# One stage reads x a group further ahead, another spreads its column sums and shares one ScalarE table, and a third moves small inverses from GpSimd to VectorE

## The edit

In the rows stage the load of group 2 is issued ahead of the loop, and the loop issues group j+3 in place of j+2. In the projection each column sum of block n−2 stands behind one item of block n (`sums_behind`); ScalarE makes the roots ahead of the next rounding of weights, and asks for one table that holds both the logarithm and the exponential; VectorE scales between its copies, and subtracts for the next weights behind the convolution. In gdn VectorE inverts both groups, the second in slots of the main loop's first iterations, and clears y; GpSimd keeps the gathers. The diff is whole:

```diff
--- before.py
+++ after.py
@@ -143,9 +143,10 @@
             load_x(1)
             for c in range(4, KC):
                 load_weights(c)
+            load_x(2)
             for j in range(NJ):
-                if j + 2 < NG:
-                    load_x(j + 2)
+                if j + 3 < NG:
+                    load_x(j + 3)
                 if j == 2:
 
                     for c in range(KC):
@@ -424,6 +425,14 @@
 
     parts = lambda n: [slice(g.start - cols[n].start, g.stop - cols[n].start) for g in blocks[n][1]]
     sums_before = {n: sum(len(blocks[m][1]) for m in normed if m < n) for n in normed}
+
+    def sums_behind(n, m):
+
+        if n - 2 not in normed:
+            return []
+        count, last = len(blocks[n - 2][1]), len(blocks[n][1]) - 1
+        return [g for g in range(count) if min(g + 1, last) == m]
+
     with Stage(nc, name) as st:
         product, copied = st.sem("product"), st.sem("copied")
         w.used = lambda n: (product, first_item[n + 1])
@@ -487,15 +496,13 @@
         def _(pe):
             pe.wait_ge(const_set, 2)
 
-            def sums(n):
-
-                for m, g in enumerate(parts(n)):
-                    k = sums_before[n] + m
-                    pe.wait_ge(squared, k + 1)
-                    if k >= 2:
-                        pe.wait_ge(logs, k - 1)
-                    pe.matmul(ss[:, k % 2, 0:g.stop - g.start], ones[:], sq[:, k % 2, 0:g.stop - g.start],
-                              start=True, stop=True).then_inc(summed, 1)
+            def sum_of(n, m):
+                k, g = sums_before[n] + m, parts(n)[m]
+                pe.wait_ge(squared, k + 1)
+                if k >= 2:
+                    pe.wait_ge(logs, k - 1)
+                pe.matmul(ss[:, k % 2, 0:g.stop - g.start], ones[:], sq[:, k % 2, 0:g.stop - g.start],
+                          start=True, stop=True).then_inc(summed, 1)
 
             for n in range(NBLK):
                 pe.wait_ge(w.ready, n + 1)
@@ -504,8 +511,8 @@
                         pe.wait_ge(copied, k - NB + 1)
                     g = items[k][1]
                     w.product(pe, acc[:, k % NB, 0:g.stop - g.start], n, xh, xl, g).then_inc(product, 1)
-                if n - 2 in normed:
-                    sums(n - 2)
+                    for m in sums_behind(n, k - first_item[n]):
+                        sum_of(n - 2, m)
 
         @block.scalar
         def _(act):
@@ -520,6 +527,7 @@
 
             def roots(n):
 
+                nc.scalar.preload_act_table_set("natural_log_exp_and_others")
                 for m, g in enumerate(parts(n)):
                     k = sums_before[n] + m
                     r = root[:, k % 2, 0:g.stop - g.start]
@@ -535,10 +543,10 @@
             for n in range(1, AHEAD):
                 w.round(act, n)
             for n in range(NBLK):
+                if n - 2 in normed:
+                    roots(n - 2)
                 if n + AHEAD < NBLK:
                     w.round(act, n + AHEAD)
-                if n - 2 in normed:
-                    roots(n - 2)
                 if n in silu:
                     y, _, _ = buffer(n)
                     if n in conv:
@@ -573,12 +581,13 @@
                 dve.tensor_tensor(to[:, at:at + g.stop - g.start], acc[:, k % NB, 0:g.stop - g.start], rstd[:, g], ALU.mult
                                   ).then_inc(copied, 1)
 
-            def scale(n):
-                y, _, _ = buffer(n)
-                for m, g in enumerate(parts(n)):
-                    k = sums_before[n] + m
+            def scale_behind(n, m):
+
+                for at in sums_behind(n, m):
+                    y, _, _ = buffer(n - 2)
+                    k, g = sums_before[n - 2] + at, parts(n - 2)[at]
                     dve.wait_ge(root_set, k + 1)
-                    dve.scalar_tensor_tensor(y[:, g], y[:, g], blocks[n][5], root[:, k % 2, 0:g.stop - g.start],
+                    dve.scalar_tensor_tensor(y[:, g], y[:, g], blocks[n - 2][5], root[:, k % 2, 0:g.stop - g.start],
                                              ALU.mult, ALU.mult).then_inc(scaled, 1)
 
             for n in range(NBLK):
@@ -588,6 +597,7 @@
                     free(n)
                     for k in ks:
                         copy(n, k, y)
+                        scale_behind(n, k - ks[0])
                     if n + AHEAD < NBLK:
                         w.subtract(dve, n + AHEAD)
                 else:
@@ -597,13 +607,12 @@
                     dve.tensor_copy(xs[:, 0:H], par[:, i, 0:H])
                     for k in ks[:-1]:
                         copy(n, k, x[:, H:])
+                        scale_behind(n, k - ks[0])
                     free(n)
                     if early:
                         dve.drain()
                         convolve(dve, [(y[:, 0:early], x[:, 0:H + early])], taps, GDN_TAPS)
                     copy(n, ks[-1], x[:, H:])
-                    if n + AHEAD < NBLK:
-                        w.subtract(dve, n + AHEAD)
                     dve.drain()
                     dve.tensor_copy(xs[:, H:], x[:, H + prompt:H + prompt + TS])
                     dve.drain()
@@ -612,8 +621,9 @@
                     convolve(dve, [(y[:, early:prompt], x[:, early:H + prompt]), (y[:, prompt:prompt + TS], xs)],
                              taps, GDN_TAPS).then_inc(convolved, 1)
                     dve.drain()
-                if n - 2 in normed:
-                    scale(n - 2)
+                    scale_behind(n, len(ks) - 1)
+                    if n + AHEAD < NBLK:
+                        w.subtract(dve, n + AHEAD)
 
 
 def constants():
@@ -984,9 +994,10 @@
         x = EARLY_GROUPS + i - LOOP_AT
         page = lambda step: [(step, x)] if EARLY_GROUPS <= x < NX else []
         late = [("page_apply", x - 1)] if EARLY_GROUPS <= x - 1 < NX else []
-        STEPS += now("turn_k") + [("old0", j)] + now("half32") + late + [("old1", j)] + now("turn_v") + page("page_scores")
-        STEPS += [("v_new0", j)] + now("join32") + page("page_turn") + [("v_new1", j), ("update0", j)]
-        STEPS += now("half64") + [("update1", j)] + now("join64") + page("page_carry")
+        one = [("solve", 1)] if i <= BLK // 5 else []
+        STEPS += now("turn_k") + [("old0", j)] + one + now("half32") + late + [("old1", j)] + one + now("turn_v") + page("page_scores")
+        STEPS += [("v_new0", j)] + now("join32") + one + page("page_turn") + [("v_new1", j), ("update0", j)] + one
+        STEPS += now("half64") + [("update1", j)] + now("join64") + one + page("page_carry")
         STEPS += [("norm_out", j), ("turn_out", j)] if has_out(j) else []
         STEPS += [("page_sum", 0)] if x == NX else []
         STEPS += [("next_w", i - NEXT_AT)] if i in range(NEXT_AT, NEXT_AT + len(next_w.hi)) else []
@@ -1041,7 +1052,7 @@
         from_here, later = (next_w.hi[0][:, n * KC // 2:(n + 1) * KC // 2] for n in range(2))
         same_block = st.sb("same_block", [P, HALF])
         blk, x_ = (st.sb(s, [P, NGROUP, BLK, BLK]) for s in ("blk", "x"))
-        part, part_1 = (st.sb(s, [P, BLK, BLK]) for s in ("part", "part_1"))
+        part = st.sb("part", [P, BLK, BLK])
         s_blk, s_x = (st.sb(s, [H, TS, TS]) for s in ("s_blk", "s_x"))
         y = mat("y", 3)
         y_s = st.sb("y_s", [P, H, P])
@@ -1261,35 +1272,9 @@
             pool.memset(r64[:], 0.0).then_inc(zeros_y_set, 1)
             for x in range(1, NBUF):
                 gather(x)
-            left = list(range(BLK - 1))
-
-            def solve_on(n):
-
-                for c in left[:n]:
-                    rest = BLK - 1 - c
-                    t_, inv, low = part_1[:, 0:c + 1, 0:rest], x_[:, 1], blk[:, 1]
-                    pool.tensor_tensor(t_, inv[:, 0:c + 1, c:c + 1].to_broadcast([P, c + 1, rest]),
-                                       low[:, c + 1:BLK, c].rearrange("p (a i) -> p a i", a=1).to_broadcast([P, c + 1, rest]),
-                                       ALU.mult)
-                    pool.drain()
-                    ins = pool.tensor_tensor(inv[:, 0:c + 1, c + 1:BLK], inv[:, 0:c + 1, c + 1:BLK], t_, ALU.subtract)
-                    if c == BLK - 2:
-                        ins.then_inc(solve_done[1], 1)
-                    pool.drain()
-                del left[:n]
-
-            pool.wait_ge(const_set, 1)
             for step, j in STEPS:
                 if step == "page_apply":
                     gather(j + NBUF)
-                    if j == 2:
-                        pool.wait_ge(block_in[1], 16)
-                    if j >= 2:
-                        solve_on(5)
-                if step == "v_new1" and j < NCH - 3:
-
-                    pool.wait_ge(pe_step, at_pe["v_new1", j])
-                    pool.memset(y[0:HALF, j % 3, :, HALF:HALF + BLK], 0.0).then_inc(cleared, 1)
 
         @block.tensor
         def _(pe):
@@ -1781,7 +1766,7 @@
                 tt(parts(m[:, j])[:, :, 0:PER:PER - 1], parts(kk[:, :, HALF:]), parts(dec[:, b, :, HALF:]), ALU.mult
                    ).then_inc(dve_step, 1)
 
```

(14 more changed lines are left out.)

## What the kernel has to compute

```python
D_MODEL = 1024; SEQ = 2048; DEC_BATCH = 8; DEC_SEQ = 8; PAST_LEN = 8192; PAGE_SIZE = 128
SB_HEADS = 8; SB_HEAD_DIM = 64; GDN_HEADS = 4; GDN_DK = GDN_DV = 128; GDN_CONV = 4; GDN_CHUNK = 64

def l2norm(x):
    xf = x.astype(jnp.float32)
    return xf * lax.rsqrt(jnp.sum(xf * xf, axis=-1, keepdims=True) + NORM_EPS)

def ab_mixer(...):
    proj = jnp.einsum('ntd,dc->ntc', xn, w_in)
    sb_q, sb_k, sb_v, sb_z, g_qkv, g_z, g_b, g_a = jnp.split(proj, splits, axis=-1)
...
    keys = jnp.concatenate([past_k.astype(k.dtype), k], axis=1)
    vals = jnp.concatenate([past_v.astype(v.dtype), v], axis=1)
    o_a = stick_breaking_attention(q, keys, vals, sb_bias, q_offset).reshape(n, t, SB_WIDTH) * jax.nn.silu(sb_z)
    qkv, new_buf = causal_conv(g_qkv, gdn_buf, conv_w)
    qkv = jax.nn.silu(qkv)
    gq, gk, gv = jnp.split(qkv, [GDN_QK_WIDTH, 2 * GDN_QK_WIDTH], axis=-1)
    gq = l2norm(gq.reshape(n, t, GDN_HEADS, GDN_DK)) * (GDN_DK ** -0.5)
    gk = l2norm(gk.reshape(n, t, GDN_HEADS, GDN_DK))
...
    o_b, new_state = gated_delta_rule(gq, gk, gv, g, beta, gdn_state)

def gated_delta_rule(q, k, v, g, beta, state):          # chunks of 64 tokens
...
    m = jnp.where(strict, jnp.einsum('nhcid,nhcjd->nhcij', k_beta, k) * decay, 0.0)
    t_inv = lax.linalg.triangular_solve(m + eye, jnp.broadcast_to(eye, m.shape),
                                        left_side=True, lower=True, unit_diagonal=True)
    u = t_inv @ (v * beta[..., None])
    w = t_inv @ (k_beta * jnp.exp(g_cum)[..., None])
...
    state, o = lax.scan(step, state.astype(f32), xs)
```

## The kernel as it stood

| | us |
|---|---|
| median of 3 runs | 1316.57 |
| lowest and highest run | 1307.20, 1316.75 |
| the profiled execution: its own time | 1315.11 |
| its span on core 0, the slowest | 1313.3 |
| spans of cores 1 to 7 | 1297.1, 1296.9, 1305.2, 1276.0, 1297.0, 1273.4, 1302.9 |
| busy on core 0: PE, VectorE, ScalarE, GpSimd | 1078.3, 604.0, 571.1, 160.8 |
| granted TensorE clock, mean of core 0 (1.00 is 2.4 GHz) | 0.900 |

### Profiler output for the unedited kernel

The page is one execution under the profiler, slowest core; times in us unless marked ns, Lnnn a source line. Parts: engine busy times, 40 slices in busy tenths (PEclk is TensorE's granted clock), DMA queues, the critical chain, the costliest instruction groups (busy, mean ns, idle before and its releaser), DMA issues. The chain is left out here.

```text
span 1313.3 us, 19104 instructions; the slowest of 8 cores (1273.4 to 1313.3 us)
## 1 busy us (share of the span) xinstructions
PE 1078.3 (82%) x7165; PEld 933.7 (71%) x7165; DVE 604.0 (46%) x1363; ACT 571.1 (43%) x1158; POOL 160.8 (12%) x213
## 2 busy tenths in 40 slices
PE   4777889897997997729999938676876997689996
PEld 4777888796996996726555527554655786689996
DVE  4232325273472562536776743363422343356673
ACT  5444513525327237126767714332533443444443
POOL 4222200000000000011000031215554200000000
PEclk9889899899998998968999959786987997889998
DMA  5323211212221222257000057746557523334551
GB/s 128 109 80 83 80 59 69 69 65 73 69 80 57 69 80 82 93 143 186 1 9 1 1 134 195 204 130 183 149 166 246 185 60 109 108 130 161 177 161 34
DMA packets 125709, 138.49 MB, mean 105 GB/s; under 512 B 44134, under 2 KB 102178, under 8 KB 124082
## 3 DMA queue, kind: packets, MB, share of 16 engines
q1 hardware_dynamic: 114752, 103.03, 27.3%
q0 software_dynamic: 9216, 33.56, 7.5%
q10 hardware_dynamic: 1650, 0.69, 0.2%
HBM read 112.71 MB, written 24.53 MB: 105 GB/s over the span
## 5 line engine op out<-in xcount | busy, mean ns | idle before, releaser
L335 PE MATMUL proj_acc<-xh,proj_w_hi 128*128 128x412 f32 (+2 forms) x400 | 136.1, 340 | 0.0
L337 PE MATMUL proj_acc<-xh,proj_w_lo 128*128 128x412 f32 (+2 forms) x400 | 135.5, 339 | 0.0
L336 PE MATMUL proj_acc<-xl,proj_w_hi 128*128 128x412 f32 (+2 forms) x400 | 135.3, 338 | 0.0
L294 PE MATMUL rows_acc<-rows_hi,xh 128*128 128x260 f32 x272 | 87.2, 321 | 46.8 <-ACT rows_out L252 30.1
L294 PEld LDWEIGHTS rows_acc<-rows_hi,xh 128*128 128x128 f32 x272 | 58.9, 217 | 49.3 <-ACT rows_out L252 31.2
L295 PE MATMUL rows_acc<-rows_hi,xl 128*128 128x260 f32 x272 | 83.8, 308 | 0.0
L296 PE MATMUL rows_acc<-rows_lo,xh 128*128 128x260 f32 x272 | 83.7, 308 | 0.0
L309 DVE SCALAR_TENSOR_TENSOR xl<-rows_x,rows_w,xh 128x128 fp32r<-128x128 f32 (+1 forms) x128 | 42.7, 388 | 82.5 <-ACT xh L215 82.4
L778 PE MATMUL pattn_z<-pattn_sp,consts 128*128 128x264 f32 (+2 forms) x272 | 76.8, 399 | 3.3 <-DVE pattn_sp L900 3.2
L335 PE MATMUL proj_acc<-xh,pw_hi 128*128 128x412 f32 (+2 forms) x208 | 75.5, 363 | 3.4 <-DVE proj_eps L557 3.4
L335 PEld LDWEIGHTS proj_acc<-xh,proj_w_hi 128*128 128x128 f32 x400 | 76.0, 190 | 0.4
(11 more groups left out here) (345 smaller groups left out, 2705.4 us busy)
## 6 DMA issues: line engine op xcount, KB each, us to landing
buf<-in_w_finish SPq DMA_DIRECT2D x48, 512.0 KB, 3.9
tmp_gdn_kv<-proj_y_wide SPq DMA_DIRECT2D x8, 1028.0 KB
raw<-in_w_proj SPq DMA_DIRECT2D x16, 512.0 KB, 5.8
gdn_kv<-tmp_gdn_kv SPq DMA_DIRECT2D x16, 512.0 KB, 5.6
rows_x<-in_x SPq DMA_DIRECT2D x15, 512.0 KB
raw<-in_w_gdn SPq DMA_DIRECT2D x12, 512.0 KB, 3.7
out_vb<-rows_out SPq DMA_DIRECT2D x16, 260.0 KB, 2.3
out_k<-proj_y_wide SPq DMA_DIRECT2D x4, 1028.0 KB
```

The costliest lines, as they stand in the source:

```text
L294: pe.matmul(o, xh[:, c, toks], hi[:, c, cols], start=(c == 0), stop=False)
L335: pe.matmul(out, w_hi(c), x_hi(c), start=(n == 0), stop=False)
L336: pe.matmul(out, w_hi(c), x_lo(c), start=False, stop=False)
L337: mm = pe.matmul(out, w_lo(c), x_hi(c), start=False, stop=(n == KC - 1))
```

## Expected

PE (TensorE) was taken as the bound in full windows, with waits in three stages; from the profiled 1315.1 us, gains of 44 (rows), 52 (projection) and 20 (gdn) gave 1199, for the median 1200 us; range 1178 to 1235.

## Timing with the edit

Run time went down by 7.1%.

The change makes the kernel faster: 1222.9 us (median of 4 runs, 1214.7 to 1261.7) against 1316.7, a ratio of 0.929 (95% interval 0.921 to 0.937); later and beside other kernels 0.926 (0.921 to 0.932), which on 1316.6 us is 1219. I had forecast 1200, 116 us less; the gain is 94 to 97. The ratios leave out executions in which one die has a lower granted clock and a longer span, as in that of 1261.7 us. In the profiled execution (1227.5 us) cores 6 and 7 were granted 0.81 from 30 to 330 us with PE always busy, and core 6 was the slowest (1225.7); the later profile of the same kernel doesn't repeat that. So I read cores 0, 3 (the slowest of the others, 1221.8) and 4, and come back to the grant at the end.

A forecast was written before the change was run, and what follows sets the result against it.

The forecast's parts named there:

- Rows, 44 us: Rows stage: loading x one group earlier hides its wait, chunks 6.18 us apart in place of 8.94; gain 44 us.
- Rival 2: Rows stage: x stays late because loads slow to 10.5 us; gain 22, time 1222 us; chance 0.09.
- Projection, 46.6 + 5.5: Projection: spreading sums and making roots early saves 46.6 us over four heads, the late subtract 5.5 at the tail.
- the new wait for a subtract: Projection's tail: PE newly waits 2.8 us for the next block's subtract, included in the tail's gain of 5.5.
- Rival 3: Projection: tables are still loaded ahead of each function; gain 40, time 1212 us; chance 0.07.
- gdn, 20 us: gdn main loop: moving GpSimd's eliminations to VectorE leaves GpSimd the gathers alone; gain 20 us, between 8 and 30.
- VectorE's cost, 3 us in my sum: gdn loop: the elimination slot ahead of the last join holds PE some 0.55 us in five iterations, 3 us.
- the 8 us for "gathers in flight": gdn loop: gathers closer together, 2 MB per iteration, slow iterations by 1.3 us; 8 us put over six.
- the forecast of 100.1: gdn loop: eight iterations after the change, 8 × 10.70 + 3 + 3.5 + 8 = 100.1 us, in place of 119.5.
- Rival 1: gdn loop: VectorE or the gathers' DMA becomes its bound; gain 9, time 1211, or 1220 with nothing left; chance 0.20.
- Rival 4: Whole kernel: denser PE work on eight cores lowers the granted clock, making it slower, 1476 or 1349 us; chance 0.02.

## Afterwards

### Why the prediction was right or wrong

- **Rows, 44 us.** The stage ends 45.7 earlier on core 0 and 42.9 on core 3 (169.5 to 126.6), at 6.14 us per chunk for 6.18. Mechanism and size held; the run with it undone, 37, is less, with some 10 of uncertainty, and on another chip. Rival 2 is out: the wait for x fell, it wasn't traded.
- **Projection, 46.6 + 5.5.** The four heads gave 365.9 − 319.4 = 46.5. The tail gave 4.3 on core 3 and 1.7 on core 0: the new wait for a subtract came at 2.82, as worked out, but I had not priced the load of the last weights, which stands on SP behind the last v's store. Rival 3, that tables are still loaded, I priced at 12 us lost; tried, it costs nothing that can be seen, because a sum of 4.2 us stays under an item.
- **gdn, 20 us: the step that was wrong in size.** The mechanism was right: the copy of the last inverse waits 2.5, for VectorE now, in place of 7.51 for GpSimd, and PE's wait for the gathers is gone. VectorE's cost, 3 us in my sum, was about 4. The mis-sized term is the 8 us for "gathers in flight". I read it from 1018.73 to 1042.77 on core 0 as a share of DMA bandwidth, for every core; it is TensorE's signals coming late beside four gathers in a row, 0 on one die and 11 to 22 on the other (93.5 against 104 to 116). So cores 4 to 7 beat the forecast of 100.1, cores 0 to 3 miss it, and the undone part is worth 12. Rival 1 named the loop and the gathers, and the time, 1219 to 1223, lies nearer to its 1211 to 1220 than to my 1200; but that is luck, as its two causes, VectorE and bandwidth, were both tried and are out. A time near 1200 with all the work done came only with the gathers spread (0.913 and 0.911), which the change doesn't do.
- **One core for all.** The sum stood on core 0, which gained 109 us in its span (1313.3 to 1204.1). The time is that of the slowest, and core 3, the slowest but for core 6 with its lower grant, gained only 83 (1305.2 to 1221.8), as its eight iterations stayed at 115.9. Had I read the same steps on core 4 beside core 0 before the change (10.7 per iteration against 12.0 with the same gathers in flight), the term would have shown itself as one die's.
- **Rival 4, the clock.** It did not decide the ratio, though core 6 set the time of the profiled execution; and I wrote against it too firmly that full windows are granted 1.00. In the first profile after, core 6 shows otherwise, and then not:

```profile
60.00:75.00 15.00, 15.00 (x114) 15.00 (x114) 6.76 (x18) 8.46 (x24) 5.40 (x6) 0.81 0.45 120
...
345.00:360.00 15.00, 15.00 (x90) 14.89 (x89) 11.08 (x17) 5.85 (x7) 0.00 (x0) 1.00 0.11 35
```

The sums there end 33 us later than on core 0 (496.3 against 462.8). 0.81 lies between the engine's two levels; it is the 13/16 that the Trainium skill gives in "TensorE: Matmul & The Clock Gate", section Seeing it yourself, and this trace bears the figure out, on cores 6 and 7 from 30 to 330 us and on 4 and 5 from some 1056 to 1179. But it is two of a die at a time where that page of the Trainium skill has the whole die: from 60 to 75 us cores 4 and 5 are as busy (15.00) and granted 1.00. What sets it off stays open: the same kernel ran without it.

### What to carry to other kernels

Where a step of a ring is late, look for what stands between the wait that truly binds (the buffer) and the issue: here a store, worth some 45 us of its stage, and in the second stage a run of sums that could stand one by one behind products, worth 46. When every core runs the same program, price a loop on a core of each die, not on the slowest alone: a term that differs between them isn't the work's. Issue GpSimd's gathers one by one between other steps rather than in a row.

### What the runs showed of the hardware

- Beside four indirect gathers by GpSimd issued some 1.24 us apart, TensorE's semaphore signals come late (2.7 and 3.4 us in the rows of core 3; 0.01 on core 4), and what waits for them goes on 0.8 to 2 us behind the last gather. Signals of ScalarE and VectorE are not held up. This shows on the cores of one die and not of the other, and which one went with the chip: cores 0 to 3 on chips 0 and 7, cores 4 to 7 on chip 9. An eighth of the bytes changes nothing; one gather in place of four, or four spaced by 2 us and more, removes it. Why only one die, and by what path, stays open.
- A grant of 0.81 with PE always busy, on two cores of a die for 120 to 300 us, in one profile of the changed kernel and in no other that was kept.
